# Interleaving prenorms with the projections, and moving scalar set-up work earlier, in a two-layer hybrid trunk

## The chip, the cores and the metric

One Trainium2 chip, eight cores. Every core runs the same program on one of the eight sequences of the batch; nothing is exchanged between cores. The time is the device time of one execution, in microseconds (us), of the slowest core. A core has TensorE (PE, matmuls into the eight PSUM banks), VectorE (DVE), ScalarE (ACT), GpSimd (POOL) and SyncE (SP); in this kernel POOL and SP only issue DMA transfers. Each engine takes its own list of instructions in order.

## The reference

Input x is (8, 2048, 1024) in f32. Layer 0 and layer 1 each do a mixer and an MLP, with norms around both:

```
h   = rmsnorm(x, w0);  proj = h @ w_in
layer 0: A = gated linear attention over (g_q, g_k, g_v, g_r, g_a)
         B = forgetting attention (FoX): softmax(q k^T / 8 + cum_q - cum_k), causal,
             cum = cumsum(log_sigmoid(f_logit + fox_b_f))      per head, over the 2048 frames
layer 1: C = attention over own and 8 previous 64-frame chunks, with relative-position bias
         D = gelu(gate) * RG-LRU(causal conv of width 4 (x_in)), per-block 64 x 64 gate weights
x   = x + rmsnorm(concat(A, B) or concat(C, D) @ w_out, w1)
x   = x + rmsnorm(square(relu(rmsnorm(x, w2) @ w_up)) @ w_down, w3)
```

## The kernel before

A core holds x transposed (`xT`, 1024 features as 8 chunks of 128 partitions, 2048 frames), the normed input `hT` (bf16) and the mixer's output `mixT` (bf16) in SBUF for the whole run. Frames are worked in `NB` = 4 blocks of 512. An "arena" of 42 KB a partition is carved anew for each phase: `new_phase()` puts a small memset on DVE (L305) that waits for all users of the old tiles, and every new tile counts as written by that memset, so the phase's loads and first writes wait for it.

The program is written out once, in order, with `S.pe`, `S.act`, `S.dve` and `S.dma`; `S.pool` puts its work on DVE. `Sched` gives each engine its instructions in the order in which they are written and adds semaphore waits from the declared reads and writes of each resource. Nothing is reordered, except that the weight conversions (POOL's DMAs from f32 weights to a bf16 scratch in HBM, L327) are moved to the front of POOL's list. Those that are first asked for up to the GLA v load ("early") start at once; all others wait for every SP transfer that was issued up to that point (`early_sync`). SP loads the converted weights into three buffers `wbuf`, used in turn (L342), and waits where a buffer is still being read.

The stages, with the lines that the change touches:

- x is loaded in 16 pieces and transposed by PE (L369 to L383).
- `prenorm_block(l, j, n, bank)` (L404): 8 times ACT squares a chunk (L395) and PE sums it over partitions (L397); ACT takes Ln and Exp (L400, L402) for 1/rms; DVE scales 8 chunks into `hT` (L409). At layer 0 and at layer 1 four such blocks run in a row.
- GLA set-up: phase memset, loads of wk, the decay weights and gnw, memsets (L557 to L562). For each block PE projects q (two groups of 8 matmuls, L570) and the low-rank a (8 matmuls, L576). After that, for each block, r (four groups, L586), which ACT turns into Silu in `mixT` (L589). Then GLA itself, 16 tiles of 128 frames, beginning with L599.
- FoX set-up: phase memset, load of fbf, load of the f weights (1024 x 8). For each block 8 matmuls (L747), ACT Exp and Ln (L750, L752), DVE negation and a running scan (L753, L755). Then a scaled copy to `cum8` (L757), 16 small transposes by PE (L759) and `ncum` (L762). For each of four head pairs, SP copies the two heads' rows of `cum8` into row 64 of `qa` (L774), PE projects q and k (L779, copied out by ACT L782 and DVE L784) and v (L791), and the attention follows. The copies out of PSUM write the same resource as the row transfers, so they wait for both.
- Out projection, MLP. Each ends a block with a post norm on DVE: two products and two adds of half a block (L434, L437); the last block's come after the last matmul.
- Layer 1: the four prenorms, phase memset, and the relative-position tables of 8 heads, each loaded into one buffer (L874) and scaled by ACT into `rel8` (L876), so that each load waits for the copy before it. Then the q, k and v weight loads, and per head pair the q, k (L889) and v (L905) projections and the attention.
- LRU: phase memset, memset of the block-diagonal tile `bd` (L994), 16 POOL transfers into it (L999), one after the other since they all write `bd`; five small SP loads (L1001 to L1005); ACT and DVE make `c8` and `c16` from lam (L1006 to L1009); then the loads of the gate and x weights. The loop has 16 steps, gate and x projections (L1028, L1032), convolution on DVE (L1047 to L1054), two matmuls with `bd` (L1055, L1056), and the recurrence.
- Out projection, MLP, and the transposed store of the result.

Of the kernel before, what the change touches and what calls it, by code (L numbers as in the profile page):

```python
# [201 lines left out]
def build_program(stop_after=99):  # L202
# [31 lines left out]
    with ExitStack() as st:  # L234
# [485 lines left out]
        if stop_after >= 0.8:  # L720
# [37 lines left out]
            for tt in range(NT):  # L758
                S.pe(lambda e, tt=tt: e.transpose(out=banks[1][:, tt * 8:(tt + 1) * 8], in_=cum[0:8, tt * 128:(tt + 1) * 128],  # L759
                                                  identity=ident_f[0:8, 0:8]),  # L760
                     r=[R_cum, R_cf], w=[R_bank[1]])
# [433 lines left out]
```

How the kernel before makes its waits and increments, by code:

```python
            def run(ename, eng):  # L148
# [2 lines left out]
                def wait(key, sem, val):  # L151
                    if waited.get(key, 0) >= val:
                        return
                    waited[key] = val
                    eng.wait_ge(sem, val)
# [8 lines left out]
                            k = ("e", d.eng)  # L164
                            need[k] = max(need.get(k, 0), d.tick)
                    for k, v in need.items():
                        if k[0] == "d":
                            wait(k, dsem[(k[1], k[2])], v)
                        else:
                            wait(k, esem[k[1]], v)
                    if op.dma:
                        if op.prev_dval:
                            wait(("d",) + op.dsem, dsem[op.dsem], op.prev_dval)
                        op.fn(eng).then_inc(dsem[op.dsem], 16)
                    else:
                        ins = op.fn(eng)
                        if op.signal:
                            ins.then_inc(esem[ename], 1)
                if ename in self.NDSEM:
                    last = {}
                    for op in q[ename]:
```

## Time and profile before

| | us |
|---|---|
| median of 2 runs | 2549.09 (2545.59 to 2552.6) |
| the profiled execution's own time | 2543.88 |
| its span on the slowest core | 2542.3 |
| spans of the eight cores | 2527.7 to 2542.3 |

| engine | busy us in the span | share |
|---|---|---|
| PE | 1901.5 | 75% |
| ACT | 1004.8 | 40% |
| DVE | 934.4 | 37% |
| POOL | 51.1 | 2% |

The chain of waits (followed back from the last instruction, at each step to what released it) is PE for 63% of the span, ACT for 13%, DMA for 9%, DVE for 9%. A busy share is an average over stages with different limits; for one stage, the timeline shows what its engines wait for. Times in the timeline count from the span's start.

### The profile page before, as it was taken

The numbers are of one execution on the slowest core, as the hardware profiler recorded it, in microseconds if no ns is written. First come the engines' busy times: TensorE is split into PE (matmuls) and PEld (weight loads), VectorE is DVE, ScalarE is ACT, GpSimd is POOL, SyncE is SP. The second block draws the span as 40 slices with busy tenths as digits, with TensorE's granted clock in tenths as the row PEclk, the third lists the DMA queues.
The fourth block names the chain that finished last, engine by engine and source line by source line (L and its number), as shares of the span: only waits on it lengthen the run. The fifth ranks groups of instructions, "written<-read, shape, count | busy, mean of one in ns | idle before, by whom it ended". The sixth has DMA issues, their size and how long they took to land.

```text
span 2542.3 us, 30432 instructions; the slowest of 8 cores (2527.7 to 2542.3 us)
## 1 busy us (share of the span) xinstructions
PE 1901.5 (75%) x10256; PEld 891.9 (35%) x10256; DVE 934.4 (37%) x1061; ACT 1004.8 (40%) x1845; POOL 51.1 (2%) x71
## 2 busy tenths in 40 slices
PE   3495527686886799999994577744557799999995
PEld 2142203233332344444441455531212244444443
DVE  1415522443443421323225255553653421323223
ACT  1434424474564332222315344436874322322212
POOL 0000000000000000000000000000000000000000
PEclk9597768897989899999996899976879899999997
DMA  8249999996102234333430200010012233333433
GB/s 152 68 45 103 106 139 112 106 107 80 51 7 94 83 133 149 133 133 132 149 133 21 71 2 2 1 52 1 1 39 94 83 133 139 138 137 133 145 137 133
DMA packets 86216, 233.70 MB, mean 92 GB/s; under 512 B 10657, under 2 KB 61106, under 8 KB 66354
## 3 DMA queue, kind: packets, MB, share of 16 engines
q1 hardware_dynamic: 32642, 182.16, 20.3%
q0 software_dynamic: 53424, 49.60, 19.0%
q8 instruction: 87, 1.43, 0.2%
q14 instruction: 63, 0.52, 0.1%
HBM read 272.92 MB, written 57.72 MB: 130 GB/s over the span
## 4 chain that ended last, share of the span: by engine, by line
PE 63%; ACT 13%; DMA 9%; DVE 9%; issue 5%; ACTq 0%; DVEq 0%; SPq 0%; POOLq 0%
PE bank L486 18%; PE bank L504 18%; PE bank L456 4%; PE bank L832 4%; DVE ftmp L961 3%; PE bank L889 3%; PE bank L815 2%; DMA arena<-x 2%; DMA arena<-arena 2%; PE bank L779 2%; ACT sqt L415 2%; ACT sqt L395 2%; DMA wbuf<-wsb 2%; PE bank L397 2%; PE bank L417 1%
## 5 line engine op out<-in xcount | busy, mean ns | idle before, releaser
L486 PE MATMUL bank<-hT,wbuf 128*128 128x512 bf16 x2048 | 452.1, 382 | 10.2 <-DVE hT L409 9.1
L504 PE MATMUL bank<-mixT,wbuf 128*128 128x512 bf16 x2048 | 451.3, 383 | 0.0
L492 DVE TENSOR_TENSOR mixT<-ftmp 128x512 bf16<-128x512 f32 x256 | 177.3, 692 | 594.9 <-PE bank L486 544.0
L486 PEld LDWEIGHTS bank<-hT,wbuf 128*128 128x128 bf16 x2048 | 201.1, 98 | 259.2 <-issue 22.7
L504 PEld LDWEIGHTS bank<-mixT,wbuf 128*128 128x128 bf16 x2048 | 201.9, 99 | 245.0 <-issue 9.1
L415 ACT ACTIVATE sqt<-bank 128x512 bf16<-128x512 f32 x128 | 76.4, 597 | 511.7 <-PE bank L504 365.9
L490 ACT ACTIVATE ftmp<-bank 128x512 f32<-128x512 f32 x256 | 152.8, 597 | 303.7 <-PE bank L486 240.8
L823 ACT ACTIVATE arena<-bank,arena 128x512 bf16<-128x512 f32 (+1 forms) x320 | 176.0, 640 | 33.3 <-PE bank L815 23.0
L434 DVE TENSOR_TENSOR arena<-arena 128x2048 f32<-128x2048 f32 x32 | 73.2, 2287 | 234.5 <-ACT arena L427 234.5
L845 DVE RECIPROCAL ftmp<-bank 64x512 f32<-64x512 f32 x32 | 107.4, 3355 | 136.9 <-PE bank L832 110.1
L832 PE MATMUL bank<-arena 128*128 128x512 bf16 (+1 forms) x320 | 124.4, 392 | 28.7 <-ACT arena L823 25.4
L397 PE MATMUL bank<-sqt,cb 128*128 128x512 bf16 x144 | 72.7, 519 | 80.6 <-ACT sqt L395 75.4
L961 DVE RECIPROCAL ftmp<-bank 64x512 f32<-64x512 f32 x32 | 107.4, 3355 | 65.3 <-PE bank L930 47.3
L456 PE MATMUL bank<-mixT,wbuf 128*128 128x512 bf16 x512 | 125.3, 389 | 0.0
L815 PE MATMUL bank<-arena 65*128 65x512 bf16 (+1 forms) x320 | 114.9, 389 | 0.0
L889 PE MATMUL bank<-hT,wbuf 128*128 128x512 bf16 x256 | 65.9, 418 | 58.8 <-DMA wbuf<-wsb 43.0
L417 PE MATMUL bank<-sqt,cb 128*128 128x512 bf16 x128 | 46.0, 380 | 82.0 <-ACT sqt L415 82.0
L779 PE MATMUL bank<-hT,wbuf 128*128 128x512 bf16 x256 | 66.2, 417 | 46.3 <-DVE arena L784 45.8
L409 DVE SCALAR_TENSOR_TENSOR hT<-xT,nw_sb,rstd 128x512 bf16<-128x512 f32 x128 | 86.2, 746 | 31.1 <-ACT rstd L402 31.1
L420 ACT ACTIVATE arena<-bank,nw_sb 128x512 f32<-128x512 f32 x128 | 87.5, 684 | 5.1 <-DVE dummyt L305 5.1
L1055 PE MATMUL bank<-arena 128*128 128x512 bf16 x16 | 7.8, 486 | 101.4 <-DVE arena L1054 64.7
L395 ACT ACTIVATE sqt<-xT 128x512 bf16<-128x512 f32 x128 | 74.2, 622 | 10.4 <-PE bank L397 7.4
(151 smaller groups left out, 2058.8 us busy)
## 6 DMA issues: line engine op xcount, KB each, us to landing
wbuf<-wsb SPq DMA_DIRECT2D x154, 1024.0 KB, 5.8
wsb<-w_up POOLq DMA_DIRECT2D x16, 1024.0 KB, 42.6
wsb<-w_dn POOLq DMA_DIRECT2D x16, 1024.0 KB, 42.6
wsb<-w_in POOLq DMA_DIRECT2D x10, 1024.0 KB, 37.8
arena<-x SPq DMA_DIRECT2D x16, 512.0 KB, 4.3
out<-arena SPq DMA_DIRECT2D x16, 512.0 KB, 2.8
wsb<-w_out POOLq DMA_DIRECT2D x4, 1024.0 KB, 37.9
arena<-relT SPq DMA_DIRECT2D x8, 320.0 KB, 3.0
```

Source lines behind the costliest of these rows:

```text
L395: S.act(lambda e, src=src, sq=sq: e.activation(out=sqt[sq][:], in_=src, func=AF.Square), r=[src_res_fn(c)], w=[R_sq[sq]])
L415: S.act(lambda e, bk=bk, sq=sq: e.activation(out=sqt[sq][:], in_=banks[bk][:, :], func=AF.Square), r=[R_bank[bk]], w=[R_sq[sq]])
L456: S.pe(lambda e, bk=bk, slot=slot, c=c, m4=m4: e.matmul(banks[bk][:, :], lhsT=wbuf[slot][:, c, m4 * 128:(m4 + 1) * 128], rhs=mixT[:, c, bl ...
L486: S.pe(lambda e, bk=bk, slot=slot, c=c, f4=f4: e.matmul(banks[bk][:, :], lhsT=wbuf[slot][:, c, f4 * 128:(f4 + 1) * 128], rhs=hT[:, c, blk] ...
L490: S.act(lambda e, bk=bk: e.activation(out=rl[bk], in_=banks[bk][:, :], func=AF.Relu), r=[R_bank[bk]], w=[R_rl[bk]])
L492: S.dve(lambda e, bk=bk, f=f: e.tensor_tensor(out=uT[:, f, :], in0=rl[bk], in1=rl[bk], op=ALU.mult), r=[R_rl[bk]], w=[R_u[f]])
L504: S.pe(lambda e, bk=bk, slot=slot, f8=f8, f=f, m4=m4, fg=fg: e.matmul(banks[bk][:, :], lhsT=wbuf[slot][:, f8, m4 * 128:(m4 + 1) * 128], rh ...
L815: S.pe(lambda e, sbk=sbk, hl=hl, kt=kt, c0=c0, qs=qs, diag=diag: e.matmul(banks[sbk][:, c0:512], lhsT=ka[0:65, hl, kt * 128:(kt + 1) * 128 ...
L823: S.act(lambda e, sbk=sbk, sb_i=sb_i, c0=c0, kt=kt, hd=hd: e.activation(out=PT[sb_i][:, c0:512], in_=banks[sbk][:, c0:512], func=AF.Exp, s ...
L832: S.pe(lambda e, obk=obk, kt=kt, hl=hl, sb_i=sb_i, c0=c0, nkt=nkt: e.matmul(banks[obk][:, c0:512], lhsT=va[:, kt, hl, :], rhs=PT[sb_i][:, ...
L889: S.pe(lambda e, c=c, slot=slot, bk=bk: e.matmul(banks[bk][:, :], lhsT=wbuf[slot][:, c, wc], rhs=hT[:, c, blk], start=(c == 0), stop=(c == ...
L961: S.dve(lambda e, po=po, pd=pd, obk=obk: e.reciprocal(out=ftmp[0][po, :], in_=banks[obk][pd, :]), r=[R_bank[obk]], w=[R_rden])
```

## The change

Layer 0: the four prenorms, the q and a projections, the r projections and the f projection with its Exp, Ln and scan become one loop over the blocks. The f weights get their own arena tile `fw` and are converted early; the scan result lies in `ftmp`, its scaled copy in rows 0 to 7 of `mixT`'s chunk 7, and `ncum` in a tile of its own that outlives the arena's phases. The prenorm's bank is 5 or 6, f shares bank 2 with a, and the transposes use bank 7. The phase memset and the GLA loads now come ahead of the prenorms. FoX begins with its memsets and the weight loads. Layer 1: the phase, the rel tables and the LRU's parameters come ahead of the prenorms, and each prenorm stands in the first head pair's q, k loop. `bd` and the other LRU parameters lie in the last 2560 bytes of the arena. The unused `GG` tiles are gone.

```diff
--- before.py
+++ after.py
...
-        if stop_after >= 0.2:
-            for n in range(NB):
-                prenorm_block(0, 0, n, 4 + (n % 2))
...
+            slot_r = wload(w_in0_d[:, 1024:1536], 8, 512)
+            fw = car.take([8, 8], BF16)
+            R_fw = ares()
+            seed(R_fw, j)
+            wload(w_in0_d[:, 3088:3096], 8, 8, dst=fw[:, :, :], R_dst=R_fw)
+            R_fbf = Res()
+            R_ncum = Res()
+            S.dma(lambda e: e.dma_start(out=fbf_p[:, :], in_=fbf_d[:, :]), w=[R_fbf])
+            S.dve(lambda e: e.tensor_scalar(out=fbf_p[:, :], in0=fbf_p[:, :], scalar1=-1.0, scalar2=None, op0=ALU.mult), r=[R_fbf], w=[R_fbf])
+            ones8 = cb16[0:8, 128:129].broadcast_to([8, 512])
+            lf = rstd[1][0:8, :]
+            R_lf = R_rstd[1]
...
             for n in range(NB):
                 blk = slice(n * 512, (n + 1) * 512)
+                prenorm_block(0, 0, n, 5 + (n % 2))
...
-            slot_r = wload(w_in0_d[:, 1024:1536], 8, 512)
-            for n in range(NB):
-                blk = slice(n * 512, (n + 1) * 512)
                 for hd in range(4):
...
+                cumb = ftmp[n % 2][0:8, :]
+                for c in range(8):
+                    S.pe(lambda e, c=c: e.matmul(banks[2][0:8, :], lhsT=fw[:, c, :], rhs=hT[:, c, blk], start=(c == 0), stop=(c == 7)),
+                         r=[R_fw, R_hT[c][n]], w=[R_bank[2]])
+                S.act(lambda e: e.activation(out=lf, in_=banks[2][0:8, :], func=AF.Exp, scale=-1.0, bias=fbf_p[:, :]),
+                      r=[R_bank[2], R_fbf], w=[R_lf])
+                S.act(lambda e: e.activation(out=lf, in_=lf, func=AF.Ln, bias=1.0), r=[R_lf], w=[R_lf])
+                S.dve(lambda e: e.tensor_scalar(out=lf, in0=lf, scalar1=-1.0, scalar2=None, op0=ALU.mult), r=[R_lf], w=[R_lf])
+                init = 0.0 if n == 0 else ftmp[(n - 1) % 2][0:8, 511:512]
+                rinit = [] if n == 0 else [R_ftmp[(n - 1) % 2]]
+                S.dve(lambda e: e.tensor_tensor_scan(out=cumb, data0=ones8, data1=lf, initial=init, op0=ALU.mult, op1=ALU.add),
+                      r=[R_lf, R_cb] + rinit, w=[R_ftmp[n % 2]])
+                S.act(lambda e: e.activation(out=mixT[0:8, 7, blk], in_=cumb, func=AF.Copy, scale=8.0),
+                      r=[R_ftmp[n % 2]], w=[R_mix[7][n]])
+                for t4 in range(4):
+                    tt = 4 * n + t4
+                    S.pe(lambda e, tt=tt, t4=t4: e.transpose(out=banks[7][:, tt * 8:(tt + 1) * 8], in_=cumb[:, t4 * 128:(t4 + 1) * 128],
+                                                             identity=ident_f[0:8, 0:8]),
+                         r=[R_ftmp[n % 2], R_cf], w=[R_bank[7]])
+            S.act(lambda e: e.activation(out=ncum_p[:, :], in_=banks[7][:, 0:128], func=AF.Copy, scale=-1.0),
+                  r=[R_bank[7]], w=[R_ncum])
             slot_v = wload(w_in0_d[:, 512:1024], 8, 512)
             early_sync = [op for op in S.q["sp"] if op.dma]
...
-            cum = car.take([T], F32, parts=8)
-            cum8 = car.take([T], BF16, parts=8)
-            fbf = car.take([1], F32, parts=8)
-            ncum = car.take([NT, 8], F32)
...
-            S.dma(lambda e: e.dma_start(out=fbf, in_=fbf_d[:, :]), w=[R_fbf])
...
-            S.dve(lambda e: e.tensor_scalar(out=fbf, in0=fbf, scalar1=-1.0, scalar2=None, op0=ALU.mult), r=[R_fbf], w=[R_fbf])
-            slot_f = wload(w_in0_d[:, 3088:3096], 8, 8)
-            for n in range(NB):
-                blk = slice(n * 512, (n + 1) * 512)
-                for c in range(8):
-                    S.pe(lambda e, c=c: e.matmul(banks[0][0:8, :], lhsT=wbuf[slot_f][:, c, 0:8], rhs=hT[:, c, blk],
-                                                 start=(c == 0), stop=(c == 7)),
-                         r=[R_w[slot_f], R_hT[c][n]], w=[R_bank[0]])
-                S.act(lambda e: e.activation(out=lf, in_=banks[0][0:8, :], func=AF.Exp, scale=-1.0, bias=fbf),
-                      r=[R_bank[0], R_fbf], w=[R_lf])
...
-                init = 0.0 if n == 0 else cum[:, n * 512 - 1:n * 512]
-                S.dve(lambda e, init=init, blk=blk: e.tensor_tensor_scan(out=cum[:, blk], data0=ones8, data1=lf, initial=init, op0=ALU.mult, op1=ALU.add),
-                      r=[R_lf, R_cb, R_cum], w=[R_cum])
-            S.act(lambda e: e.activation(out=cum8, in_=cum, func=AF.Copy, scale=8.0), r=[R_cum], w=[R_cum8])
...
             S.pool(lambda e: e.memset(ka[64:65, :, :], 1.0), w=[R_ka])
...
-                    S.dma(lambda e, hl=hl, hd=hd: e.dma_start(out=qa[64:65, hl, :], in_=cum8[hd:hd + 1, :]), r=[R_cum8], w=[R_qa])
+                    S.dma(lambda e, hl=hl, hd=hd: e.dma_start(out=qa[64:65, hl, :], in_=mixT[hd:hd + 1, 7, :]), r=list(R_mix[7]), w=[R_qa])
...
-            for n in range(NB):
-                prenorm_block(1, 0, n, 4 + (n % 2))
             car, j = new_phase()
...
+            TAIL = 2560
+            tailc = Carver()
+            tailc.off = ARENA_BYTES - TAIL
+            bd = tailc.take([2, 4, 128], BF16)
...
+            tail_res = [Res() for _ in range(7)]
+            R_bd, R_cw, R_cbias, R_lba, R_lbx, R_lam, R_c8 = tail_res
+            seed(tail_res, j)
+            S.pool(lambda e: e.memset(bd[:, :, :, :], 0.0), w=[R_bd])
+            for wi, wd in enumerate((lwa_d, lwx_d)):
+                for blk8 in range(8):
+                    c = blk8 // 2
+                    o = (blk8 % 2) * 64
+                    S.dma(lambda e, wi=wi, wd=wd, blk8=blk8, c=c, o=o: e.dma_start(out=bd[o:o + 64, wi, c, o:o + 64], in_=wd[blk8, :, :]),
+                          r=[], w=[R_bd], q="pool")
+            S.dma(lambda e: e.dma_start(out=cw, in_=cw_d[:, :]), w=[R_cw])
+            S.dma(lambda e: e.dma_start(out=cbias, in_=cb_d[:, :]), w=[R_cbias])
+            S.dma(lambda e: e.dma_start(out=lba, in_=lba_d[:, :]), w=[R_lba])
+            S.dma(lambda e: e.dma_start(out=lbx, in_=lbx_d[:, :]), w=[R_lbx])
+            S.dma(lambda e: e.dma_start(out=lam, in_=lam_d[:, :]), w=[R_lam])
+            S.act(lambda e: e.activation(out=c8, in_=lam, func=AF.Exp, scale=-1.0), r=[R_lam], w=[R_c8])
+            S.act(lambda e: e.activation(out=c8, in_=c8, func=AF.Ln, bias=1.0), r=[R_c8], w=[R_c8])
+            S.dve(lambda e: e.tensor_scalar(out=c16, in0=c8, scalar1=-16.0, scalar2=None, op0=ALU.mult), r=[R_c8], w=[R_c8])
+            S.dve(lambda e: e.tensor_scalar(out=c8, in0=c8, scalar1=-8.0, scalar2=None, op0=ALU.mult), r=[R_c8], w=[R_c8])
...
                 for n in range(NB):
                     blk = slice(n * 512, (n + 1) * 512)
+                    if hp == 0:
+                        prenorm_block(1, 0, n, 7)
                     for (slot, dstt, R_dst, bk) in ((slot_q, qT2, R_q2, 0), (slot_k, kT2, R_k2, 1)):
...
             car, j = new_phase()
-            bd = car.take([2, 4, 128], BF16)
...
+            arena_res.extend(tail_res)
...
-            GG_ = [car.take([512], F32) for _ in range(3)]
...
-            seed([R_bd, R_cw, R_cbias, R_lba, R_lbx, R_lam, R_c8] + R_XC_ + R_XCb_ + R_GG_ + R_RR_ + R_II_ + R_AA_ + R_MM_ + R_XH + R_HH, j)
-            S.pool(lambda e: e.memset(bd[:, :, :, :], 0.0), w=[R_bd])
...
-            S.dma(lambda e: e.dma_start(out=cw, in_=cw_d[:, :]), w=[R_cw])
...
-            S.act(lambda e: e.activation(out=c8, in_=lam, func=AF.Exp, scale=-1.0), r=[R_lam], w=[R_c8])
...
             slot_g = wload(w_in1_d[:, 1536:2048], 8, 512)
             slot_x = wload(w_in1_d[:, 2048:2560], 8, 512)
```

## Rows read from the trace of the kernel before

**Rows 1.** Stretch: PE, PEld, DVE, ACT, POOL busy (xcount), PEclk, DMA share, GB/s

```profile
88.00:110.00 22.00, 12.71 (x24) 2.34 (x23) 15.50 (x24) 16.12 (x28) 0.00 (x0) 0.50 0.00 0
```

**Rows 2.** Timeline, layer 0's front: start, duration, instruction, count, [idle before <-releaser]

```profile
79.22 0.69 DVE L383 COPY xT<-bank 128x512 f32<-128x512 f32 x1 [2.45 <-PE bank L374]
...
86.98 5.39 DVE L409 SCALAR_TENSOR_TENSOR hT<-xT,nw_sb,rstd 128x512 bf16<-128x512 f32 x8 [7.06 <-ACT rstd L402]
...
94.44 5.39 DVE L409 SCALAR_TENSOR_TENSOR hT<-xT,nw_sb,rstd 128x512 bf16<-128x512 f32 x8 [2.08 <-ACT rstd L402]
...
114.98 0.07 DVE L305 MEMSET dummyt<- 128x8 f32 x1
...
116.44 5.68 SPq L342 DMA_DIRECT2D wbuf<-wsb  x3
121.28 0.28 DVE L560 CAST arena<-arena 17x256 bf16<-17x256 f32 x1 [6.24 <-DMA arena<-wa_aug]
...
150.59 1.28 ACT L589 ACT_TABLE_LOAD   x1 [2.99 <-PE bank L586]
...
152.63 24.33 PE L586 MATMUL bank<-hT,wbuf 128*128 128x512 bf16 x112 [0.39 <-ACT mixT L589]
176.80 1.04 PE L599 MATMUL bank<-arena,hT 128*128 128x256 bf16 x8
```

**Rows 3.** Timeline of POOL: first and last issue of the later conversions

```profile
152.80 3.48 POOL L327 DMA_DIRECT2D wsb<-w_in  x4 [132.97 <-issue]
...
596.21 0.83 POOL L327 DMA_DIRECT2D wsb<-w_dn  x1 [8.50 <-DMA wsb<-w_dn]
```

**Rows 4.** Timeline, FoX start

```profile
329.43 0.07 DVE L305 MEMSET dummyt<- 128x8 f32 x1
...
358.88 3.31 PE L747 MATMUL bank<-hT,wbuf 128*8 128x512 bf16 x8 [32.52 <-DMA wbuf<-wsb]
...
362.34 0.68 ACT L750 ACTIVATE ftmp<-bank,arena 8x512 f32<-8x512 f32 x1 [34.51 <-PE bank L747]
...
364.43 1.21 DVE L755 TENSOR_TENSOR_SCAN arena<-cb,ftmp 8x512 f32<-8x512 bf16 x1 [0.17 <-DVE ftmp L753]
...
377.88 7.43 SPq L774 DMA_DIRECT2D arena<-arena  x2
...
393.12 1.07 ACT L782 ACTIVATE arena<-bank 64x512 bf16<-64x512 f32 x2 [14.95 <-DMA arena<-arena]
```

**Rows 5.** Timeline, ACT after second head pair's rows; SP, fourth pair's rows

```profile
491.58 1.07 ACT L782 ACTIVATE arena<-bank 64x512 bf16<-64x512 f32 x2 [21.36 <-DMA arena<-arena]
...
663.38 2.20 SPq L774 DMA_DIRECT2D arena<-arena  x2
```

**Rows 6.** Timeline, layer 1's front

```profile
1353.13 2.29 DVE L437 TENSOR_TENSOR xT<-xT,arena 128x2048 f32<-128x2048 f32 x1
...
1381.78 27.72 SPq L874 DMA_DIRECT2D arena<-relT  x8
...
1384.81 0.74 ACT L876 ACTIVATE arena<-arena 128x640 bf16<-128x640 f32 x1 [8.70 <-DMA arena<-relT]
...
1413.78 0.74 ACT L876 ACTIVATE arena<-arena 128x640 bf16<-128x640 f32 x1 [4.69 <-DMA arena<-relT]
...
1434.67 1.95 PE L905 MATMUL bank<-wbuf,hT 128*128 128x128 bf16 x32
```

**Rows 7.** Timeline, LRU start

```profile
1682.38 0.07 DVE L305 MEMSET dummyt<- 128x8 f32 x1
...
1688.34 0.20 ACT L1006 ACTIVATE arena<-arena 128x4 f32<-128x4 f32 x1 [11.31 <-DMA arena<-lam]
...
1692.29 3.57 PE L1028 MATMUL bank<-hT,wbuf 128*128 128x512 bf16 x8 [14.68 <-DMA wbuf<-wsb]
...
1702.16 0.43 DVE L1054 CAST arena<-arena 128x512 bf16<-128x512 f32 x1
...
1728.65 0.58 PE L1055 MATMUL bank<-arena 128*128 128x512 bf16 x1 [27.29 <-DMA arena<-lwx]
```

More of the change, by code:

```diff
@@ L248, in build_program @@
         sqt = [sb("sqt%d" % i, [128, 512], BF16) for i in range(2)]
+        ncum_p = sb("ncum_p", [128, NT * 8], F32)
+        fbf_p = sb("fbf_p", [8, 1], F32)
         arena = sb("arena", [128, ARENA_BYTES // 2], BF16)
@@ L736, in build_program @@
+            R_qa, R_ka, R_va = ares(3)
             R_PT = ares(3)
-            seed([R_qa, R_ka, R_va, R_cum, R_cum8, R_fbf, R_ncum] + R_PT, j)
-            S.dma(lambda e: e.dma_start(out=fbf, in_=fbf_d[:, :]), w=[R_fbf])
+            seed([R_qa, R_ka, R_va] + R_PT, j)
             S.pool(lambda e: e.memset(va[:, :, 0, 64:128], 1.0), w=[R_va])
             S.pool(lambda e: e.memset(va[:, :, 1, 0:64], 1.0), w=[R_va])
-            S.dve(lambda e: e.tensor_scalar(out=fbf, in0=fbf, scalar1=-1.0, scalar2=None, op0=ALU.mult), r=[R_fbf], w=[R_fbf])
@@ L757, in build_program @@
-            S.act(lambda e: e.activation(out=cum8, in_=cum, func=AF.Copy, scale=8.0), r=[R_cum], w=[R_cum8])
[L758 to L761, printed above, removed]
-            S.act(lambda e: e.activation(out=ncum, in_=banks[1][:, 0:128].rearrange("p (a b) -> p a b", a=NT), func=AF.Copy, scale=-1.0),
-                  r=[R_bank[1]], w=[R_ncum])
@@ L872, in build_program @@
             S.pool(lambda e: e.memset(qT2[:, :, :], 0.0), w=[R_q2])
+            TAIL = 2560
+            tailc = Carver()
+            tailc.off = ARENA_BYTES - TAIL
+            assert car.off <= ARENA_BYTES - TAIL
+            bd = tailc.take([2, 4, 128], BF16)
+            cw = tailc.take([16], F32)
+            cbias = tailc.take([4], F32)
+            lba = tailc.take([4], F32)
+            lbx = tailc.take([4], F32)
+            lam = tailc.take([4], F32)
+            c8 = tailc.take([4], F32)
+            c16 = tailc.take([4], F32)
+            tail_res = [Res() for _ in range(7)]
[17 more added lines that the diff above has]
+            S.dve(lambda e: e.tensor_scalar(out=c8, in0=c8, scalar1=-8.0, scalar2=None, op0=ALU.mult), r=[R_c8], w=[R_c8])
             for hd in range(8):
@@ L972, in build_program @@
             car, j = new_phase()
-            bd = car.take([2, 4, 128], BF16)
-            cw = car.take([16], F32)
-            cbias = car.take([4], F32)
-            lba = car.take([4], F32)
-            lbx = car.take([4], F32)
-            lam = car.take([4], F32)
-            c8 = car.take([4], F32)
-            c16 = car.take([4], F32)
+            arena_res.extend(tail_res)
             XH = [car.take([3 + 512], F32) for _ in range(3)]
@@ L989, in build_program @@
             HH = [car.take([512], F32) for _ in range(2)]
-            R_bd, R_cw, R_cbias, R_lba, R_lbx, R_lam, R_c8 = ares(7)
-            R_XC_, R_XCb_, R_GG_, R_RR_, R_II_, R_AA_, R_MM_ = ares(2), ares(2), ares(3), ares(2), ares(2), ares(2), ares(2)
+            R_XC_, R_XCb_, R_RR_, R_II_, R_AA_, R_MM_ = ares(2), ares(2), ares(2), ares(2), ares(2), ares(2)
             R_XH = ares(3); R_HH = ares(2)
-            seed([R_bd, R_cw, R_cbias, R_lba, R_lbx, R_lam, R_c8] + R_XC_ + R_XCb_ + R_GG_ + R_RR_ + R_II_ + R_AA_ + R_MM_ + R_XH + R_HH, j)
-            S.pool(lambda e: e.memset(bd[:, :, :, :], 0.0), w=[R_bd])
-            for wi, wd in enumerate((lwa_d, lwx_d)):
-                for blk8 in range(8):
-                    c = blk8 // 2
-                    o = (blk8 % 2) * 64
-                    S.dma(lambda e, wi=wi, wd=wd, blk8=blk8, c=c, o=o: e.dma_start(out=bd[o:o + 64, wi, c, o:o + 64], in_=wd[blk8, :, :]),
-                          r=[], w=[R_bd], q="pool")
-            S.dma(lambda e: e.dma_start(out=cw, in_=cw_d[:, :]), w=[R_cw])
-            S.dma(lambda e: e.dma_start(out=cbias, in_=cb_d[:, :]), w=[R_cbias])
-            S.dma(lambda e: e.dma_start(out=lba, in_=lba_d[:, :]), w=[R_lba])
-            S.dma(lambda e: e.dma_start(out=lbx, in_=lbx_d[:, :]), w=[R_lbx])
-            S.dma(lambda e: e.dma_start(out=lam, in_=lam_d[:, :]), w=[R_lam])
-            S.act(lambda e: e.activation(out=c8, in_=lam, func=AF.Exp, scale=-1.0), r=[R_lam], w=[R_c8])
-            S.act(lambda e: e.activation(out=c8, in_=c8, func=AF.Ln, bias=1.0), r=[R_c8], w=[R_c8])
-            S.dve(lambda e: e.tensor_scalar(out=c16, in0=c8, scalar1=-16.0, scalar2=None, op0=ALU.mult), r=[R_c8], w=[R_c8])
-            S.dve(lambda e: e.tensor_scalar(out=c8, in0=c8, scalar1=-8.0, scalar2=None, op0=ALU.mult), r=[R_c8], w=[R_c8])
+            seed(R_XC_ + R_XCb_ + R_RR_ + R_II_ + R_AA_ + R_MM_ + R_XH + R_HH, j)
+            assert car.off <= ARENA_BYTES - TAIL, car.off
             slot_g = wload(w_in1_d[:, 1536:2048], 8, 512)
```

9 lines of the change are left out of this document (1 added, 8 removed).

## The prediction

> **What bounds the kernel now.** I read the chain of waits first: TensorE (PE) holds most of it, nearly all in the two MLPs, which the change leaves alone. So only the four places that the diff touches count, and in each the question is what PE waits for. I read them in the timeline, engine by engine, and one stage in the table of stretches.
>
> Layer 0's front runs from the last copy of x (ends 79.9) to the first GLA matmul at 176.80 [rows 2]. Four prenorms come first, then a wait for weights, because the phase memset on VectorE (DVE) stands behind all 32 scalings (114.98), then projections close together. In the prenorms PE holds a granted clock of 0.50, which is 1.2 GHz [rows 1].
>
> At the FoX start the phase memset is at 329.43, and real work at 393.12. PE waits 32.52 us for the small f weights, then works through four short chains of Exp, Ln and scan, and then waits for the two bias rows that go into qa one after the other [rows 4].
>
> Layer 1's front: the rel chain (eight times load, then copy on ScalarE, ACT) begins only when the prenorms are done, and the weights stand behind it on SP [rows 6]. At the LRU start the block-diagonal weights come in sixteen serial transfers, and PE waits 27.29 us for the last [rows 7].
>
> **FoX start: -48.3 us.** The f matmuls, scans, transposes and the fbf load leave this place, so the row transfers no longer wait for them: they go out at the phase memset instead of 377.88, and 377.88 - 329.43 = 48.45, less 0.15 for the issue [rows 4]. The q and k loads no longer stand behind a phase, and find their slots free during GLA. Late next are the two rows themselves (15.2 us from issue to 393.12), which stay exposed; the copy from mixT instead of cum8 has the same size. The pair has taken 2.20 to issue in the fourth head pair and held ACT for 21.36 in the second [rows 4, 5], so the term lies between -61 and -42; I keep 15.2, the row of this very place.
>
> **LRU start: -35.9 us.** The bd transfers, the five small loads and c8 go to layer 1's front; POOL has long sent its conversions by then (last issue 596.21 [rows 3]). The gate and x weights no longer stand behind a phase on SP, so PE can start when bank 0 is free, at 1682.4 instead of 1692.29. From that first matmul to the end of the bf16 cast of the convolution are 10.3 us (1702.59 - 1692.29), so the bd matmul comes at 1692.75 instead of 1728.65 [rows 7]. Two us either way for PE's clock there.
>
> **Layer 0's front: +46.7 us.** Interleaving is written in program order, and every engine takes its queue in that order. ACT's squares for block n+1 stand behind block n's copy of the scan result, and DVE's scalings behind the scan, so nothing of a prenorm runs beside the projections of the block before. Three costs:
> - A new wait: DVE multiplies fbf ahead of the first scaling. fbf is SP's eighth load after the phase. The sixth is issued 7.1 us after the phase memset (116.44 + 5.68 - 114.98), two more issues make 7.6, and a small load arrives about 6.3 later (114.98 to 121.28). The phase is now at 79.95, so scaling starts near 94.0 instead of 86.98 [rows 2]: +7.0, between +2 and +11. All scalings, and PE's first projection, queue behind it.
> - A block's body is 21.5 us: eight scalings (5.39) with the first q group beside them, 5.9; the second q group at 1.2 GHz, 3.4 (eight matmuls took 3.31 when PE had idled [rows 4]); a, 2.6, between that and warm (8 x 0.217 = 1.74, from 24.33 for 112); four r groups 6.95 plus 0.39 for the table load, with some lag, 7.7; f 1.85 [rows 2].
> - The links between blocks, 13.2 us each: from f's end a table load of 1.28, then Exp to scan end 3.3 (362.34 to 365.64 [rows 4]), a copy (like the Exp, 0.68) and hand-overs, 5.5; then squares to the first scaling, 7.7 (blocks paced by ACT alone followed each other at 7.46, 86.98 to 94.44 [rows 2], and a hand-over comes first).
>
> Sum from the first scaling to GLA: 7.0 + 4 x 21.5 + 3 x 13.2 + 5.2 (last chain and transposes) = 137.8, against 176.80 - 86.98 = 89.8: +48.0. GLA's own first table load falls away, -1.3. With a warm clock after each prenorm (-2.5 a block) and the early end of fbf it is +32, with a cold a and the late end +54. I take the cold side because these stretches look like [rows 1].
>
> Here the change sets Silu between Exp and Ln in every block, eight table loads where there were two. The row has 1.28 us for one, and 0.39 of PE's idle time [rows 2]. The Trainium skill, in "ScalarE: Activation LUTs" (What ACT_TABLE_LOAD costs), adds a drain of about 1.38 us to each load, and its Rules for kernel authors say to finish one table set before the next: by that, an estimate, four exposed loads cost 5.5 us more and the time is 2554. No row quoted here prices the drain.
>
> **Layer 1's front: +28.7 us.** The phase memset moves ahead of the prenorms, to the end of the MLP's last add (1355.4). lam's Exp runs 5.96 us after a phase (1682.38 to 1688.34 [rows 7]) and stands ahead of the rel copies on ACT; the five loads stand ahead of rel on SP. First rel copy: 1362.1. The last one starts 29.0 later, as before (1384.81 to 1413.78 [rows 6]), and ends at 1391.9. Only then come the squares of block 0: they stand behind the rel copies, in the open. Block 0's k group ends 7.7 + 5.9 + 3.4 + 0.1 later, 1409.0. Each further block adds the k copy (0.75), making 17.85; the fourth ends at 1462.5. The v groups began at 1434.67 [rows 6]: +27.8, and 0.9 for a colder start. Bounds +21 (warm k groups) and +32 (bd's transfers beside rel). DVE's memsets for bd, va and qT2 end well inside the rel chain; without that cover they would cost some 8 us.
>
> **Late conversions: +13 us.** The conversions wait for the GLA v load, and that for the last q group: issued near 94 + 3 x 34.7 + 9.3 = 207, landing by 214 instead of ahead of 152.80, so all go 61 us later and the last is issued near 657 instead of 596 [rows 3]. Four are in flight. The fourth head pair's rows, now near 662, found the queue clear at 663.38 (2.20 for both issues); now they meet conversions, at 15.2: +13, between 0 and +19 [rows 4, 5]. The f conversion joins the early ones: nothing while x's loads cover it, at most the 8.50 between two issues [rows 3]. The unused GG tiles, the slot shift and bank 7 cost nothing.
>
> **Sum:** -48.3 - 35.9 + 46.7 + 28.7 + 13 = +4.2. On the profiled execution's own 2543.88 (span 2542.3) that is 2548.1; the median of the two runs, 2549.09, is 5 above that execution and 1 above the forecast.
>
> **The rivals.**
> - The interleaving hides the prenorms, so both fronts cost nothing: 2543.9 - 48.3 - 35.9 = 2460. For it: PE does idle through the prenorms [rows 1]. Against it: the squares stand behind block n's last copy on ACT. 5%.
> - Slower: PE stays at 1.2 GHz through layer 0's whole bodies, since each now follows 13 us of sparse work. r and f, 40 matmuls, at 0.2 us more each, and a at 0.8: 8.7 a block, 35 in all, 2583. It decides where the r groups run: above 12 us for four groups it holds. With the upper ends of fbf and rel it passes 2600. Against it: the r groups follow close on one another, as in [rows 2]. 9%.
> - The small waits are light: rows as quick as in [rows 5] at the fourth pair, fbf at its early end, k groups warm: 2548 - 13 - 5 - 7 = 2523. For it: conversions may end early. 16%.
> - The LRU hoist doesn't do what it says, since bd's transfers come late on POOL: 2584. Against it: three hundred us between layer 1's front and the LRU. 2%.
>
> **The numbers.** The forecast as worked out has 68%. Within its own bounds, taken as independent, it spreads by some 28 us; with the third rival the range is 2520 to 2578, which leaves out the first rival, most of the second and tails. Two per cent is 51 us, about what a measurement of this kernel can tell from no change. Faster by more: the first rival, 4%. Slower by more: half of the second, and tails, 6%. Within: 90%.
>
> **What would show it.** In the changed profile: rows issued right at the FoX phase; the first bd matmul within 12 us of the LRU phase; between layer 0's blocks a stretch of 12 to 15 us without projection matmuls, and a first GLA matmul near 224; a first scaling near 94; layer 1's squares only after the last rel copy, v groups near 108 us after the MLP's last add instead of 79; row transfers of the fourth pair slower than 2.20. Squares of block n+1 beside r groups of block n would make it wrong, and so would a first GLA matmul before 205.

## The result, and the profile after

| | before | after |
|---|---|---|
| median, us | 2549.4 (17 runs) | 2560.02 (19 runs) |
| ratio | 1 | 1.0039, interval 1.0028 to 1.0049 |
| span on core 5, us | 2542.3 | 2552.7 |

The change costs about 10 us. The forecast was 2548, and the range (2520 to 2578) holds the time, but the small loss is larger than its uncertainty and was not forecast. In some executions of most versions the cores of one half of the chip, or of both, run longer at a lower granted clock (0.77 against 0.88 in one of e2); the ratio and every time below leave these out (medians of the others: 2547.6 before, 2557.6 after).

The page of the changed kernel shows its slowest core, number 3; every other reading here is from core 5 unless another is named; it is also the core of the rows shown of before. First the page (span, and busy time by engine):

```profile
span 2556.9 us, 30431 instructions; the slowest of 8 cores (2540.2 to 2556.9 us)
PE 1936.0 (76%) x10256; PEld 899.3 (35%) x10256; DVE 934.3 (37%) x1061; ACT 1015.5 (40%) x1854; POOL 51.1 (2%) x71
```

Cutting both traces of core 5 at the same events gives the balance. The right column is the prediction's term.

| from, to | before | after | measured | predicted |
|---|---|---|---|---|
| start, first square (x is loaded) | 78.84 | 103.13 | **+24.3** | 0, at most +8.5 |
| first square, first scaling | 8.14 | 15.72 | +7.6 | +7.0 |
| first scaling, first GLA matmul | 89.82 | 128.52 | +38.7 | +39.7 |
| GLA, to the FoX phase memset | 152.63 | 152.88 | +0.3 | 0 |
| FoX phase, first copy by ACT | 63.69 | 16.23 | -47.5 | -48.3 |
| then to the end of MLP 0's last add | 962.30 | 965.2 | +2.9 | **+13** |
| then to layer 1's first v group | 79.25 | 106.0 | +26.8 | +28.7 |
| v group, LRU phase memset | 247.7 | 246.3 | -1.4 | 0 |
| LRU phase, first bd matmul | 46.27 | 11.28 | -35.0 | -35.9 |
| then to the end | 813.65 | 807.4 | -6.3 | 0 |

Seven of the terms came within 2 us. Two did not: x arrived 24 us late, and the late conversions held up nothing. The last row is not the change's doing: a later version with the same code there (e2) took 812.3, and core 3 of the kernel before 807.1. That the time fell inside the range is luck in part: the 24 us that were not forecast met 10 that were forecast and did not come, and the 6 of the last row.

The timeline of core 5 at layer 0's front (start, duration, engine, line, operation, count, [idle before <-releaser]) answers to [rows 2]:

```profile
69.46 1.94 PE L376 MATMUL bank<-cf,arena 128*128 128x128 f32 x8 [26.66 <-DMA arena<-x]
103.13 1.14 ACT L397 ACTIVATE sqt<-xT 128x512 bf16<-128x512 f32 x2
118.74 0.14 DVE L572 TENSOR_SCALAR fbf_p<-fbf_p 8x1 f32<-8x1 f32 x1 [4.54 <-DMA fbf_p<-fbf]
118.85 5.39 DVE L411 SCALAR_TENSOR_TENSOR hT<-xT,nw_sb,rstd 128x512 bf16<-128x512 f32 x8
119.75 8.64 PE L582 MATMUL bank<-hT,wbuf 128*128 128x512 bf16 x16 [10.07 <-DVE hT L411]
130.29 3.63 PE L595 MATMUL bank<-hT,wbuf 128*128 128x512 bf16 x16
139.88 1.28 ACT L604 ACT_TABLE_LOAD   x1 [1.26 <-PE bank L602]
143.27 1.21 DVE L610 TENSOR_TENSOR_SCAN ftmp<-cb,rstd 8x512 f32<-8x512 bf16 x1 [0.17 <-DVE rstd L607]
144.57 0.63 ACT L612 ACTIVATE mixT<-ftmp 8x512 bf16<-8x512 f32 x1 [2.00 <-DVE ftmp L610]
145.11 1.13 ACT L397 ACTIVATE sqt<-xT 128x512 bf16<-128x512 f32 x2
152.87 5.39 DVE L411 SCALAR_TENSOR_TENSOR hT<-xT,nw_sb,rstd 128x512 bf16<-128x512 f32 x8 [8.39 <-ACT rstd L404]
```

In the first line PE waits 26.66 us for one piece of x. From 118.74 on stands what was forecast: the scaling goes as fbf is ready, the squares of block 1 start (145.11) just as ACT's copy of block 0's scan ends (144.57 + 0.63), and the block period is 152.87 - 118.85 = 34.0 us (forecast 34.7).

The same view at the other three places answers to [rows 4, 6, 7]:

```profile
400.25 0.07 DVE L307 MEMSET dummyt<- 128x8 f32 x1
400.41 8.73 SPq L774 DMA_DIRECT2D arena<-mixT  x2
416.48 1.07 ACT L782 ACTIVATE arena<-bank 64x512 bf16<-64x512 f32 x2 [17.83 <-DMA arena<-mixT]
...
1381.81 0.07 DVE L307 MEMSET dummyt<- 128x8 f32 x1
1418.54 0.74 ACT L905 ACTIVATE arena<-arena 128x640 bf16<-128x640 f32 x1 [4.65 <-DMA arena<-relT]
1419.18 1.14 ACT L397 ACTIVATE sqt<-xT 128x512 bf16<-128x512 f32 x2
1444.43 5.39 DVE L411 SCALAR_TENSOR_TENSOR hT<-xT,nw_sb,rstd 128x512 bf16<-128x512 f32 x8 [9.83 <-ACT rstd L404]
1461.71 5.39 DVE L411 SCALAR_TENSOR_TENSOR hT<-xT,nw_sb,rstd 128x512 bf16<-128x512 f32 x8 [9.62 <-ACT rstd L404]
1487.70 1.95 PE L936 MATMUL bank<-wbuf,hT 128*128 128x128 bf16 x32
...
1734.04 0.07 DVE L307 MEMSET dummyt<- 128x8 f32 x1
1734.12 3.57 PE L1034 MATMUL bank<-hT,wbuf 128*128 128x512 bf16 x8 [5.01 <-DVE dummyt L307]
1745.32 0.38 PE L1061 MATMUL bank<-arena 128*128 128x512 bf16 x1 [1.36 <-DVE arena L1046]
```

The rows for qa go out 0.16 us after the FoX phase and are what ACT waits for next. In layer 1 the first square stands right behind the eighth rel copy, and the blocks follow at 17.28 us (forecast 17.85). At the LRU the bd matmul comes 11.28 us after the phase.

**Where the 24 us are.** The stretches 29 to 50 and 50 to 72 us (columns as in [rows 1]: PE, PEld, DVE, ACT, POOL, clock, DMA share, GB/s), first before, then after:

```profile
29.00:50.00 21.00, 3.88 (x16) 3.14 (x16) 1.38 (x2) 1.19 (x2) 0.00 (x0) 1.00 1.00 166
50.00:72.00 22.00, 13.74 (x61) 11.34 (x62) 4.84 (x7) 4.18 (x7) 0.00 (x0) 0.68 0.62 168
```

```profile
29.00:50.00 21.00, 3.88 (x16) 3.14 (x16) 1.38 (x2) 1.20 (x2) 0.00 (x0) 0.52 0.97 87
50.00:72.00 22.00, 1.94 (x8) 1.57 (x8) 0.43 (x1) 0.60 (x1) 0.00 (x0) 0.50 0.93 73
```

The DMA engines are about as busy (0.97 for 1.00) or busier (0.93 for 0.62), and move about half. What is missing, (166 - 87) x 21 + (168 - 73) x 22 in KB, is 3.7 MB, and at 167 GB/s that is 22 us. The DMA view of after names the transfer (issues up to 29 us, KB each, median us to landing):

```profile
wsb<-w_in POOLq DMA_DIRECT2D x1, 16.0 KB, 47.4
```

This is the f conversion: 16 KB, on the way for 47 us. It consists of 1,024 rows of 8 numbers, 32 bytes of f32 turned into 16 bytes of bf16. A load of x between 29 and 72 us took 18.9 us to land, against 4.0 before. In these 43 us the packets of POOL's queue took 68.0% of the 16 engines' time, against 37.5% before, and moved less (1.36 MB for 1.77); SP's queue was left 26.8%, against 43.2%.

### The profile page after: what moved, and what is told of

Same layout as the page of the kernel before. It is cut to its first block, busy times and chain, and to the rows that moved or that the text cites. A ratio compares the mean times of both kernels' runs of the same rounds, so it can differ in the third digit from the quotient of the medians.

```text
span 2556.9 us, 30431 instructions; the slowest of 8 cores (2540.2 to 2556.9 us)
## 1 busy us (share of the span) xinstructions
PE 1936.0 (76%) x10256; PEld 899.3 (35%) x10256; DVE 934.3 (37%) x1061; ACT 1015.5 (40%) x1854; POOL 51.1 (2%) x71
## 4 chain that ended last, share of the span: by engine, by line
PE 65%; ACT 13%; DVE 9%; DMA 8%; issue 5%; SPq 0%; ACTq 0%; DVEq 0%
PE bank L488 18%; PE bank L506 17%; PE bank L458 4%; PE bank L832 4%; DMA arena<-x 3%; PE bank L920 3%; DVE ftmp L992 3%; PE bank L815 3%; DMA arena<-mixT 2%; PE bank L779 2%; ACT sqt L417 2%; ACT sqt L397 2%; PE bank L399 2%; PE bank L582 1%; PE bank L419 1%
## 5 line engine op out<-in xcount | busy, mean ns | idle before, releaser
L488 PE MATMUL bank<-hT,wbuf 128*128 128x512 bf16 x2048 | 452.0, 382 | 10.6 <-DVE hT L411 9.5
L823 ACT ACTIVATE arena<-bank,ncum_p 128x512 bf16<-128x512 f32 (+1 forms) x320 | 178.1, 640 | 37.9 <-PE bank L815 26.3
L832 PE MATMUL bank<-arena 128*128 128x512 bf16 (+1 forms) x320 | 130.3, 411 | 26.2 <-ACT arena L823 21.9
L815 PE MATMUL bank<-arena 65*128 65x512 bf16 (+1 forms) x320 | 122.0, 412 | 0.0
L779 PE MATMUL bank<-hT,wbuf 128*128 128x512 bf16 x256 | 66.2, 417 | 53.2 <-DVE arena L784 52.8
L920 PE MATMUL bank<-hT,wbuf 128*128 128x512 bf16 x256 | 78.2, 449 | 27.3 <-DVE mixT L993 15.0
L376 PE MATMUL bank<-cf,arena 128*128 128x128 f32 x128 | 30.8, 424 | 73.8 <-DMA arena<-x 73.8
```

The lines of the kernel that those rows point to most:

```text
L488: S.pe(lambda e, bk=bk, slot=slot, c=c, f4=f4: e.matmul(banks[bk][:, :], lhsT=wbuf[slot][:, c, f4 * 128:(f4 + 1) * 128], rhs=hT[:, c, blk] ...
L815: S.pe(lambda e, sbk=sbk, hl=hl, kt=kt, c0=c0, qs=qs, diag=diag: e.matmul(banks[sbk][:, c0:512], lhsT=ka[0:65, hl, kt * 128:(kt + 1) * 128 ...
L823: S.act(lambda e, sbk=sbk, sb_i=sb_i, c0=c0, kt=kt, hd=hd: e.activation(out=PT[sb_i][:, c0:512], in_=banks[sbk][:, c0:512], func=AF.Exp, s ...
L832: S.pe(lambda e, obk=obk, kt=kt, hl=hl, sb_i=sb_i, c0=c0, nkt=nkt: e.matmul(banks[obk][:, c0:512], lhsT=va[:, kt, hl, :], rhs=PT[sb_i][:, ...
L920: S.pe(lambda e, c=c, slot=slot, bk=bk: e.matmul(banks[bk][:, :], lhsT=wbuf[slot][:, c, wc], rhs=hT[:, c, blk], start=(c == 0), stop=(c == ...
```

## The experiments

Theory S: the short rows of the f conversion keep the 16 shared DMA engines busy while x is loaded. Theory P: it is the conversion's place on POOL, between r and v, which would delay v and leave x to contend with it later. Both had to explain +24.

**e1: the kernel before, with this conversion added early.** Nothing else of the change.

```diff
             slot_r = wload(w_in0_d[:, 1024:1536], 8, 512)
+            wconv(w_in0_d[:, 3088:3096], 8, 8)
```

> The kernel before, with one thing of the change alone: the f weights' conversion (16 KB) is issued between the r and the v conversion, so during the x loads. Theory S (its 1,024 short rows keep the DMA engines busy and x waits): the first square of layer 0 comes near 104 instead of 78.8, and the time rises by about 20 to 25 us, ratio 1.008 to 1.010. Rival N (the f conversion is hidden beside x, as the prediction had it, and the late x of the changed kernel has another cause): first square at 79 to 87, ratio 1.000 to 1.003.

Measured: 2569.44 us, ratio 1.0093 [1.0071, 1.0115]. The stretches again:

```profile
29.00:50.00 21.00, 3.88 (x16) 3.14 (x16) 1.38 (x2) 1.20 (x2) 0.00 (x0) 1.00 0.92 88
50.00:72.00 22.00, 1.94 (x8) 1.57 (x8) 0.12 (x1) 0.60 (x1) 0.00 (x0) 1.00 0.94 74
```

First square at 103.81. One transfer of 16 KB, moved 136 us forward (152.80 to 16.91) in an otherwise unchanged kernel, costs 24 us. POOL's queue takes 65.5% of the engines' time from 29 to 72 us. The clock plays no part: here it is granted in full (1.00) and x is as late as in after (0.50).

**e2: the change without the conversion.** SP loads the f weights as f32, DVE casts them.

```diff
-            wload(w_in0_d[:, 3088:3096], 8, 8, dst=fw[:, :, :], R_dst=R_fw)
+            S.dma(lambda e: e.dma_start(out=fw32, in_=w_in0_d[:, 3088:3096].rearrange("(k p) n -> p k n", p=128)), w=[R_fw32])
...
+                if n == 0:
+                    S.dve(lambda e: e.tensor_copy(out=fw[:, :, :], in_=fw32), r=[R_fw32], w=[R_fw])
```

> The changed kernel without the f conversion: SP loads the 32 KB of f weights as f32 after the r weights, and DVE casts them after block 0's scalings. Theory S: first square back near 79, the rest of the front as in the changed kernel, so about 25 us off the time: 2535, ratio to the kernel before 0.993 to 0.996. Rival N: first square stays near 104, ratio 1.003 to 1.005.

Measured: 2534.5 us, 0.9952 [0.9934, 0.997]; first square at 78.29, GLA at 220.43 (224.8 by the prediction's terms). The rest of the change is a small gain. SP's load of the same 1,024 rows of 32 bytes, without a cast and issued after x, landed in 7.7 us, among weight loads (84.13 to 91.80 us: DMA share 0.88, 192 GB/s). So 1,024 short rows need not be slow; something else of the conversion (its cast, its queue or its destination in HBM) belongs to the cost.

**e3: the change with the conversion in its place, the same number of bytes in 128 rows of 256 bytes.** They are other weights, so the result is not the reference's, and only the time is read.

```diff
-            wload(w_in0_d[:, 3088:3096], 8, 8, dst=fw[:, :, :], R_dst=R_fw)
+            wlong = w_in0_d[0:128, 0:64].rearrange("p (k n) -> p k n", k=8)
+            fdst = wsb[fidx][:, 0:64].rearrange("p (k n) -> p k n", k=8)
+            fop = S.dma(lambda e: e.dma_start(out=fdst, in_=wlong), w=[Rf], q="pool")
...
```

> The changed kernel with the f conversion in its place, but from 128 rows of 256 B in place of 1,024 rows of 32 B (so the forget gates are made from other weights). Theory S (the short rows are the cost, not one more conversion ahead of v): first square at 79 to 84, time near 2535. Rival P (the cost is the place: v is pushed back by one and meets more of x's loads): first square still at 95 or later, time near 2555 to 2560.

Measured: 2531.0 us (one run); first square at 78.47.

```profile
29.00:50.00 21.00, 5.19 (x23) 4.48 (x24) 1.38 (x2) 1.28 (x3) 0.75 (x1) 1.00 1.02 169
50.00:72.00 22.00, 13.63 (x58) 11.03 (x58) 4.84 (x7) 4.23 (x8) 0.00 (x0) 1.00 0.62 171
```

Same place, same number of bytes, and x comes as in before; POOL's queue takes 37.6% of the engines' time from 29 to 72 us, as in before. P falls, S stands. With equal bytes, fewer rows are also longer rows; which of the two counts is not told apart.

**e4: e2 with layer 1's prenorms again in a row**, behind the phase and ahead of the rel copies.

```diff
+            for n in range(NB):
+                prenorm_block(1, 0, n, 4 + (n % 2))
...
-                    if hp == 0:
-                        prenorm_block(1, 0, n, 7)
```

> As f_direct, and in layer 1 the four prenorms are written in a row again, behind the phase memset and ahead of the rel copies; LRU parameters stay hoisted. Theory Q (each engine takes its list in order, so the interleaved prenorm runs in the open, and rel's copies ahead of the squares add their 30 us): from the phase memset to the first v group about 69 us instead of 102.7, so some 33 us off, 2502 and a ratio near 0.982 if f_direct comes to 2535. Rival O (interleaving is even, the 23 us come from the rel tables' later start on ACT and SP): no more than 10 us off.

Measured: 2502.1 us, one run, so there is no ratio. Phase to first v group on core 5: 1429.13 - 1360.24 = 68.9, against 105.9 in after. Interleaving layer 1 cost 37 us there, and 32 in the whole time (2534.5 - 2502.1). With the hoisted phase alone this front is 10 shorter than before's 79.25.

**e5: e4 with layer 0's prenorms in a row too**, ahead of the projection loop.

```diff
+            for n in range(NB):
+                prenorm_block(0, 0, n, 5 + (n % 2))
...
             for n in range(NB):
                 blk = slice(n * 512, (n + 1) * 512)
-                prenorm_block(0, 0, n, 5 + (n % 2))
```

> As l1_in_a_row, and in layer 0 the four prenorms are written in a row ahead of the projection loop; the f chain stays in the loop. Theory Q (program order: a prenorm behind a block's scan runs in the open): the prenorms again overlap one another, three links of 7.7 us and the paced first q groups fall away; from the first scaling to the first GLA matmul about 103 us in place of 128, so 25 off, near 2477, ratio 0.972. Rival T (the front's length comes from the table loads and the f chain, not from where the prenorms stand): at most 8 us off, 2494, ratio 0.979.

Measured: 2477.6 us, 0.9722 [0.970, 0.9744]; first scaling to GLA 196.58 - 92.63 = 104.0 on core 5, against 128.5 in after. It is still 14 more than before's 89.82: the scan chains of f, since PE waits 4.8 to 4.9 us for the scan in each of the four blocks, ahead of the small transposes.

**e6: e4 with the prenorm woven into the block before.** The squares of block n+1 stand on ACT between block n's q and a copies, their Ln and Exp ahead of the Silus, its scalings on DVE beside the r groups; the copy and transposes of a scan wait until the next block's a; fbf is loaded at the program's start.

```diff
                 for pr in range(2):
+                    if m < NB:
+                        pre_sq(m, 2 * pr, pb)
+                        pre_sq(m, 2 * pr + 1, pb)
...
+                    if hd == 0 and m < NB:
+                        pre_st(m, 6, pb)
+                        pre_st(m, 7, pb)
+                        pre_end(0, 0, m, pb)
...
+                if n > 0:
+                    f_tail(n - 1)
...
```

> As l1_in_a_row, but layer 0 is written so that the squares of block n+1 stand among block n's q and a groups, its Ln and Exp ahead of block n's Silus, its scalings beside the r groups; the scan's copy and transposes stand behind the next block's a group; fbf is loaded at the program's start. Theory Q: the same work with the same table loads, yet the prenorms are now hidden: first GLA matmul near 173 in place of 220, about 47 us off l1_in_a_row, 2455, ratio 0.964. Rival T: the table loads still cost, first GLA matmul no earlier than 205, ratio 0.976 or more.

Measured: 2458.04 us, 0.9638 [0.9616, 0.9659]; GLA at 171.8 to 175.7 on six cores, as expected, where the granted clock from 105 to 165 us was 1.00; at 186.1 and 183.48 on cores 4 and 5, where it was 0.81. The timeline of core 5, at block 1:

```profile
117.20 1.13 ACT L536 ACTIVATE sqt<-xT 128x512 bf16<-128x512 f32 x2
118.73 2.27 PE L622 MATMUL bank<-hT,wbuf 128*128 128x512 bf16 x8
...
128.24 0.63 ACT L433 ACTIVATE rstd<-rstd 128x512 f32<-128x512 f32 x1
128.89 1.28 ACT L655 ACT_TABLE_LOAD   x1
128.97 5.39 DVE L548 SCALAR_TENSOR_TENSOR hT<-xT,nw_sb,rstd 128x512 bf16<-128x512 f32 x8 [4.47 <-ACT rstd L433]
130.19 1.08 ACT L655 ACTIVATE mixT<-bank 128x512 bf16<-128x512 f32 x2
```

Squares lie beside q matmuls, scalings beside r. The same instructions and table loads in another order of the queues are 44 us faster than e4 (2502.1 - 2458.04; fbf at the start is 3 to 5 of it, by e8), so the links between the blocks came from the order, not from the number of table loads.

**e7: e6 with layer 1 woven.** Prenorm 0 first, the squares of the other three between the rel copies (three chunks each), where ACT waits for rel loads anyway.

```diff
-            for n in range(NB):
-                prenorm_block(1, 0, n, 4 + (n % 2))
+            prenorm_block(1, 0, 0, 4)
...
+                for qn in range(3 * hd, 3 * hd + 3):
+                    pn = 1 + qn // 8
+                    pre_sq(pn, qn % 8, 4 + pn % 2)
+                    pre_st(pn, qn % 8, 4 + pn % 2)
...
```

> As l0_woven, and in layer 1 the first prenorm stands ahead of the rel tables, the other three are written among the rel copies on ACT. Theory Q: from layer 1's phase memset to the first v group about 58 us in place of 69, so 10 off l0_woven, 2445, ratio 0.960. Rival R (ACT has no room between the rel copies): 69 us or more, no gain over l0_woven.

Measured: 2444.6 us, 0.959 [0.9569, 0.9612]; phase to first v group on core 5: 1373.87 - 1313.76 = 60.1 us, against 68.4 in e6.

**e8: e2 with fbf loaded and negated at the program's start**, for the +7.0.

```diff
+        S.dma(lambda e: e.dma_start(out=fbf_p[:, :], in_=fbf_d[:, :]), w=[R_fbf])
+        S.dve(lambda e: e.tensor_scalar(out=fbf_p[:, :], in0=fbf_p[:, :], scalar1=-1.0, scalar2=None, op0=ALU.mult), r=[R_fbf], w=[R_fbf])
...
```

> As f_direct, with fbf loaded and negated at the program's start. Theory (the first scaling waits for fbf on DVE): first scaling 2 to 5 us earlier than in f_direct (near 88 to 89, as DVE's cast and memsets for GLA still stand ahead of it), the time some 4 us lower. Rival (DVE waits for something else there): first scaling at 91 to 94 as in f_direct.

Measured: 2531.67 us (one run). First square and first scaling on core 5, in e2 and then in e8:

```profile
78.29 1.14 ACT L397 ACTIVATE sqt<-xT 128x512 bf16<-128x512 f32 x2
...
91.91 2.74 DVE L411 SCALAR_TENSOR_TENSOR hT<-xT,nw_sb,rstd 128x512 bf16<-128x512 f32 x4
```

```profile
80.35 1.14 ACT L401 ACTIVATE sqt<-xT 128x512 bf16<-128x512 f32 x2
...
88.01 0.28 DVE L563 CAST arena<-arena 17x256 bf16<-17x256 f32 x1 [6.58 <-DMA arena<-wa_aug]
...
90.64 3.92 DVE L415 SCALAR_TENSOR_TENSOR hT<-xT,nw_sb,rstd 128x512 bf16<-128x512 f32 x6
```

13.6 us become 10.3 (14.9 become 10.3 on core 3): the wait was fbf's, but about 2 us of the 7.6 stay without it (before had 8.14). The set-up of GLA on DVE, which the change also put ahead of the scalings, is in that place: in e8 DVE waits 6.58 us for the transfer of wa_aug, casts it, and clears GLA's tiles until 90.71, when the scalings begin. This was not tried alone.

**e9: e7 with the two rows of qa as resources of their own**, read by the QK matmuls alone, so that the copies out of PSUM no longer wait for them. **e10: after with only that.** The edit is the same:

```diff
+            R_qr = ares(2)
...
-                    S.dma(lambda e, hl=hl, hd=hd: e.dma_start(out=qa[64:65, hl, :], in_=mixT[hd:hd + 1, 7, :]), r=list(R_mix[7]), w=[R_qa])
+                    S.dma(lambda e, hl=hl, hd=hd: e.dma_start(out=qa[64:65, hl, :], in_=mixT[hd:hd + 1, 7, :]), r=list(R_mix[7]), w=[R_qr[hl]])
...
-                                r=[R_ka, R_qa], w=[R_bank[sbk]])
+                                r=[R_ka, R_qa, R_qr[hl]], w=[R_bank[sbk]])
```

> As l1_woven, and the two row transfers into qa have a resource of their own, one for each head, so that neither waits for the other and the q copies out of PSUM no longer wait for either; only the attention's first matmuls do. Theory W (15 to 22 us at the start of each of the first three head pairs is the wait for these rows, and nothing else is late there): the rows land beside the q, k and v projections (some 26 us), about 50 us off l1_woven: 2395, ratio 0.940. Rival V (another wait takes its place, weights or the conversions' transfers): no more than 15 us off, 2430 or more.

> The changed kernel with only the rows' resources apart as in rows_apart. Theory W: three waits of 16, 16 and 22 us go, about 50 us off the changed kernel: 2508, ratio to the kernel before 0.984. Rival V: 2545 or more.

Measured: e9 2397.8 us, 0.9413 [0.9395, 0.9432]; e10 2507.8 us, 0.9841 [0.9812, 0.9869]. In e9's timeline at the FoX phase the copy by ACT follows 0.5 us behind the memset, where after has 16.23:

```profile
332.87 0.07 DVE L307 MEMSET dummyt<- 128x8 f32 x1
333.02 1.34 SPq L826 DMA_DIRECT2D arena<-mixT  x2
333.36 0.59 ACT L834 ACTIVATE arena<-bank 64x512 bf16<-64x512 f32 x1 [2.10 <-PE bank L831]
```

The row waits, of which the prediction kept the first exposed at 15.2, are worth 2557.6 - 2507.8 = 50 us over the four head pairs (47 from e7 to e9). e9 is the fastest version here, 150 us below before and 160 below after.

## Why the prediction was wrong

**The step that failed** is the half sentence on the f conversion: "nothing while x's loads cover it, at most the 8.50 between two issues". It measured +24.3, shown alone by e1 and by its absence in e2 and e3. Two errors are in it. x's loads were taken as a cover, but they are what the stage waits for, and they run on the DMA engines that the conversion occupies: SP's 16 loads of x and POOL's conversions share them. And 8.50 is the pace of other transfers, each 1 MB; a row of count and bytes prices a transfer only if its rows look the same.

The price stood in the trace of before, one row below the one used. There the f conversion is the first of the four late ones ([rows 3], 152.80). The next row of POOL's timeline is

```profile
176.37 0.83 POOL L327 DMA_DIRECT2D wsb<-w_out  x1 [20.08 <-DMA wsb<-w_in]
```

so the first free place came after 20.08 us, where 1 MB transfers later gave one after 8.5 to 10.4. The stretch tells it too (the conversion's own, then ordinary ones):

```profile
152.80:183.00 30.20, 27.27 (x132) 12.62 (x130) 0.00 (x0) 10.94 (x20) 4.32 (x5) 1.00 0.64 33
...
215.00:260.00 45.00, 28.56 (x181) 13.94 (x181) 26.33 (x64) 21.16 (x58) 3.35 (x4) 0.73 1.02 104
```

33 GB/s against 104. In e1, where f's conversion is not among these four, the same 30.2 us from the first issue (178.93 to 209.13) move 94 GB/s. In before this was hidden: PE was busy for 27.27 of the 30.20 us. By these rows the term would have been some +20 to +24, an estimate, and the forecast about 2570 (2557 without the +13).

The Trainium skill, in "DMA: Bandwidth & Descriptors" (Rules for kernel authors), says that DMAs issued from several engines all run on the same 16 DMA engines and interleave, and that transfers under 64 KB pay mostly overhead. The trace agrees with both (x's loads at 18.9 us instead of 4.0; 16 KB in 47.4).

**Late conversions, +13**: measured +2.9 for the whole stretch in which it lies. This fell with the same error. Taking the f conversion out of the late chain shortened that chain: first to last issue 596.21 - 152.80 = 443.4 in before, 658.50 - 236.35 = 422.2 in after, and 417.0 in e1, which moves nothing else. So by the fourth pair's rows (last issued at 692.5 in after) the last conversion had been out for 34 us; with the longer chain it would have been 13. That this spared the fourth pair is argued from these times, not tried. The last issue itself came at 658.50, as forecast (657), by luck: the chain began at 236.35 instead of 214 and was 21 us shorter. Who waited for row transfers behind the first pair in before, and for all pairs in after (line L774's users: us, times):

```profile
  ACT arena L782: 37.1, 2
```

```profile
  ACT arena L782: 55.5, 3
```

With the 14.95 of before's first pair that is 52.1 against 55.5: three waits in each, none in the fourth pair. The lower bound, 0, held.

**What held.** The FoX term (-47.5 against -48.3): rows issued right at the phase, and still exposed. The LRU term (-35.0 against -35.9). Layer 0's loop (+38.7 against +39.7) and layer 1's front (+26.8 against +28.7): the squares of a block start after the last copy of the block before, as argued from the order of the queues, and e4 to e7 show that the order is the cause. The +7.0 for fbf measured +7.6, of which e8 removes 3.3 to 4.6 (against e2), so its mechanism was right for a part only: GLA's set-up on DVE, which the prediction did not count, holds the scalings as well.

**The drain.** In the block's chain the table load starts at 139.88, when f's last matmul ends, and Exp starts 1.30 us later. In e6, ACT ends an operation at 128.24 + 0.63 = 128.87, loads at 128.89 and computes at 130.19. The Trainium skill's extra 1.38 us for each load ("ScalarE: Activation LUTs", What ACT_TABLE_LOAD costs) is not in these rows, and the sum without it came within 1 us.

**The rivals.** Hidden prenorms did not happen in after; e6 shows what they take. PE at 1.2 GHz through the whole body did not either: 16 r matmuls took 3.63 us in each block, while the q groups ran as taken (8.64 for 16, granted clock 0.50). bd's transfers were early enough. Of the light waits (2523) one came: the fourth pair did not wait; fbf took its time, and layer 1's blocks came close to their forecast period.

**Left open**: how the engines spend their time on a short row, and whether the cast counts; e2's load of as many short rows, without a cast, was quick, but differs in queue and destination too.

## What to carry to other kernels

Work that is moved to "idle" time on a queue still uses the DMA engines: price it by its own issue to landing and by the GB/s of the stretch in which it ran, and ask what waits for DMA at the new place. Interleaving in program order hides nothing unless the next step's instructions stand ahead of the previous step's tail on every in-order engine; put in a row the prenorms were 57 us faster here (e2 to e5), woven across steps 33 us more (e5 to e7, fbf's 3 to 5 included). A wait of one producer on a resource that it doesn't touch (a row of a tile shared by name) was worth 47 to 50 us here.
